# Front stage of a layer: modulation weights loaded and used in two channel halves, tokens turned by a scaled-identity product, first projection group split by halves

## What was changed

- `w_ada`'s first columns are loaded in two passes over channel halves: for channels 0 to 511 the shift and scale columns of all eight row blocks, then the same for channels 512 to 1023. A half (512 channels, `c`) goes through product, evacuation, turning and `modT` by itself.
- Each token tile is turned as it lands, by a product with a diagonal matrix of its reciprocal norms, copied to `hT` unmodulated, and modulated there in place. The separate pass that scaled the tokens is gone, and the square root is taken tile by tile.
- The first projection group keeps five banks open: all five tiles over channels 0 to 511, with the second half's modulation products between them, then all five over the rest. Its weights come as two transfers.
- The 67 small writes of the bias rows on VectorE stand after unit 5, the history transposes before the second half of the group, and the `rest_rows` steps one unit later, but for the last.

```diff
-    REST_AFTER = [4 + 3 * k for k in range(KD)]
+    bank_of = lambda n: n if n < TILES else 2 * ((n - TILES) % 3)
+    BIAS_AFTER = TILES
+    REST_AFTER = [5, 8, 11, 14, 17, 20, 23, 25]
...
         def _(sp):
...
-            for k in range(KD):
-                sp.dma_start(homes[k], t["w_ada"][0, k * P:(k + 1) * P, 0:WA]).then_inc(a_in[k], 16)
+            def first_columns(c):
+                for k in range(KD):
+                    sp.dma_start(homes[c][k // 2][:, k % 2], t["w_ada"][0, k * P:(k + 1) * P, 0:WA].rearrange("p (w n) -> p w n", w=2)[:, :, c * WC:(c + 1) * WC]).then_inc(a_in[c][k // 2], 16)
+            def first_weights(c, done):
+                w = groups[0][1]
+                sp.dma_start(wring[:, 0, c * KC:(c + 1) * KC, 0:w], wv[:, c * KC:(c + 1) * KC, KV0:KV0 + w]).then_inc(done, 16)
...
-            weights(0)
+            first_columns(0)
+            first_weights(0, w0_in)
+            first_columns(1)
+            first_weights(1, w_in[0])
+            sp.dma_start(hist, ...)
             weights(1)
             weights(2)
...
         def _(act):
+            def root_mean(i):
+                ...  Square with accum_out, then Sqrt, of tile i
+            def take_turned(i):
+                act.wait_ge(xT_ps, i + 1)
+                src = PS[:, 2 * (i % 2) + 1, 0:KC * ROWS[i]]
+                nc.scalar.copy(hT[:, KC:KD, i * P:i * P + ROWS[i]], src.rearrange("p (k n) -> p k n", k=KC)).then_inc(hx_a, 1)
+            for c in range(2):
+                act.wait_ge(a_ps, (c + 1) * KD)
+                for j in range(2, 4):
+                    nc.scalar.copy(rowsA[c][:, j * 256:(j + 1) * 256], PS[strip(j), 5, c * 256:(c + 1) * 256]).then_inc(row_a, 1)
+                act.wait_ge(modT_ok, 2 * c + 2)
+                act.wait_ge(hx_v, TILES)
+                for k in range(c * KC, (c + 1) * KC, 2):
+                    nc.scalar.activation(hT[:, k, 0:SEQ], hT[:, k, 0:SEQ], ACT.Identity, scale=modT[:, 1, k, 0:1], bias=modT[:, 0, k, 0:1]).then_inc(hT_a, 1)
...
         def _(dve):
+            def scaled_identity(i):
+                ...
+                V.tensor_scalar(diag[0:r, i, 0:r], m.ident[0:r, 0:r], ssq[0:r, 2, i:i + 1], None, ALU.mult).then_inc(dg_ok, 1)
+            def prompt(k):
+                V.tensor_scalar(hT[:, k, 0:SEQ], hT[:, k, 0:SEQ], modT[:, 1, k, 0:1], modT[:, 0, k, 0:1], ALU.mult, ALU.add).then_inc(hT_v, 1)
+            for c in range(2):
+                ...  rows out, modT of the half, prompt(c * KC + 1), prompt(c * KC + 3), the sampled tokens
...
+                if n == BIAS_AFTER:
+                    bias_rows()
...
         def _(pe):
+            def turn(i):
+                ...
+                for k in range(KD):
+                    dst = PS[:, 2 * (i % 2) + k // KC, k % KC * r:(k % KC + 1) * r]
+                    last = MM(dst, xt(i)[0:r, k * P:(k + 1) * P], diag[0:r, i, 0:r], start=True, stop=True)
+            for i in range(TILES):
+                turn(i)
+            pe.wait_ge(cT_ok, 1)
+            for q in range(KD // 2):
+                first_rows(0, q)
+            turn_rows(0)
+            pe.wait_ge(w0_in, 16)
...
+            for i in range(TILES):
+                first_products(i, 0)
+                if i < KD // 2:
+                    first_rows(1, i)
+            turn_rows(1)
+            ...  history and conv-weight transposes
+            pe.wait_ge(w_in[0], 16)
+            for i in range(TILES):
+                first_products(i, 1)
```

More of the change, by code:

```diff
@@ L117, in stage_front @@
     c_in, v_in, rb_in = sem("c_in"), sem("v_in"), sem("rb_in")
-    a_in = [sem(f"a_in{k}") for k in range(KD)]
+    a_in = [[sem(f"a_in{c}_{q}") for q in range(KD // 2)] for c in range(2)]
     b_in, bb_in = [sem(f"b_in{k}") for k in range(2)], sem("bb_in")
@@ L122, in stage_front @@
     rb_ok, rb_out, pchain, masks = sem("rb_ok"), sem("rb_out"), sem("m_pchain"), sem("masks")
-    x_in, sq, rt, rc, xn_ok, xT_ps, hT_a, hT_v = [sem(f"x_in{i}") for i in range(TILES)], sem("sq"), sem("rt"), sem("rc"), sem("xn_ok"), sem("xT_ps"), sem("hT_a"), sem("hT_v")
-    w_in = [sem(f"w_in{i}") for i in range(3)]
+    x_in, sq, rt, rc, dg_ok, xT_ps, hT_a, hT_v = [sem(f"x_in{i}") for i in range(TILES)], sem("sq"), sem("rt"), sem("rc"), sem("dg_ok"), sem("xT_ps"), sem("hT_a"), sem("hT_v")
+    hx_a, hx_v, by_ok = sem("hx_a"), sem("hx_v"), sem("by_ok")
+    w_in, w0_in = [sem(f"w_in{i}") for i in range(3)], sem("w0_in")
     z_ps, z_v, z_a, dch = sem("z_ps"), sem("z_v"), sem("z_a"), sem("p_dch")
@@ L147, in stage_front @@
     LAST_A = max(n for n, u in enumerate(units) if u[0] != QG and own[n] == "a")
-    HIST_AFTER = 1
-    REST_AFTER = [4 + 3 * k for k in range(KD)]
+    bank_of = lambda n: n if n < TILES else 2 * ((n - TILES) % 3)
+    BIAS_AFTER = TILES
+    REST_AFTER = [5, 8, 11, 14, 17, 20, 23, 25]
     ROWS_AFTER = REST_AFTER[-1] + 2
+    KC = KD // 2
+    WC = KC * P
     strip = lambda j: slice(32 * j, 32 * j + NSEQ)
@@ L173, in stage_front @@
         flat = lambda a: a[:, :, :].rearrange("p a b -> p (a b)")
-        junk = flat(hT)[:, 0:D]
-        rowsA = flat(hT)[0:NSEQ, D:D + WA]
         mix = flat(m.mixT)
+        junk = mix[:, 0:D]
+        rowsA = [mix[32:32 + NSEQ, (1 + c) * D:(2 + c) * D] for c in range(2)]
+        diag = flat(m.qT)[:, 0:TILES * P].rearrange("p (i n) -> p i n", n=P)
         rrow = mix[0:H, D:D + 2 * RB_W].rearrange("p (v w) -> p v w", v=2)
         rowsB = mix[:, D + 2 * RB_W:2 * D + 2 * RB_W].rearrange("p (q n) -> p q n", q=2)
-        homes = [flat(m.xc)[:, k * WA:(k + 1) * WA] for k in range(3)] + [flat(m.z)[:, k * WA:(k + 1) * WA] for k in range(3)] + [spare[:, k * WA:(k + 1) * WA] for k in range(2)]
+        pair = lambda a, q: a[:, q * 4 * WC:(q + 1) * 4 * WC].rearrange("p (k w n) -> p k w n", k=2, w=2)
+        homes = [[pair(spare, 0), pair(spare, 1), pair(flat(m.xc), 0), pair(flat(m.xc), 1)],
+                 [pair(flat(m.xc), 2), pair(flat(m.z), 0), pair(flat(m.z), 1), pair(flat(m.z), 2)]]
         slotB = [m.raw[:, 0], spare]
@@ L187, in evacuate @@
             c, w, chan = groups[g]
-            b = 2 * (n % 3)
+            b = bank_of(n)
             if chan:
@@ L209, in evacuate @@
                 copy(dst, src).then_inc(done, 1)
-        BANK = [0, 1, 2, 3, 4, 1, 3, 5]
         @block.sync
@@ L235, in rest @@
                 if k == 0:
-                    sp.wait_ge(xT_ps, KD + 1)
+                    sp.wait_ge(xT_ps, TILES)
                 elif k == 1:
@@ L241, in rest @@
                 sp.dma_start(slotB[k % 2], t["w_ada"][0, k * P:(k + 1) * P, WA:]).then_inc(b_in[k % 2], 16)
-            sp.dma_start(m.pt[:, :], t["page_table"].rearrange("b p -> (b p)").unsqueeze(0)).then_inc(pt_in, 16)
-            weights(0)
+            first_columns(0)
+            first_weights(0, w0_in)
+            first_columns(1)
+            first_weights(1, w_in[0])
+            sp.dma_start(hist, t["state_conv"][0].rearrange("b j c -> (b j) c")).then_inc(hist_in, 16)
+            sp.dma_start(convw, t["conv_w"][0]).then_inc(hist_in, 16)
             weights(1)
             weights(2)
-            sp.dma_start(hist, t["state_conv"][0].rearrange("b j c -> (b j) c")).then_inc(hist_in, 16)
-            sp.dma_start(convw, t["conv_w"][0]).then_inc(hist_in, 16)
+            sp.dma_start(m.pt[:, :], t["page_table"].rearrange("b p -> (b p)").unsqueeze(0)).then_inc(pt_in, 16)
             for j in range(4):
@@ L324, in _ @@
             pool.wait_ge(rb_ok, 2 * (BUCKETS + 1) + 1)
-            pool.wait_ge(z_ps, 1)
+            pool.wait_ge(z_ps, 2 * TILES)
             pool.dma_start(m.rb_dram.ap().rearrange("v h w -> h v w"), rrow[:, :, :]).then_inc(rb_out, 16)
@@ L346, in _ @@
             nc.scalar.activation(crow, crow, ACT.Silu).then_inc(silu_ok, 1)
-            act.wait_ge(dch, 1)
-            for i in range(TILES):
+            act.wait_ge(const, 1)
+            def root_mean(i):
                 r = ROWS[i]
@@ L352, in _ @@
                 act.wait_ge(sq, i + 1)
[L353 to L366, removed]
+                nc.scalar.activation(ssq[0:r, 1, i:i + 1], ssq[0:r, 0, i:i + 1], ACT.Sqrt, scale=1.0 / D, bias=m.eps[0:r, 0:1]).then_inc(rt, 1)
+            def take_turned(i):
+                act.wait_ge(xT_ps, i + 1)
+                src = PS[:, 2 * (i % 2) + 1, 0:KC * ROWS[i]]
+                nc.scalar.copy(hT[:, KC:KD, i * P:i * P + ROWS[i]], src.rearrange("p (k n) -> p k n", k=KC)).then_inc(hx_a, 1)
+            root_mean(0)
+            for i in range(1, TILES):
+                root_mean(i)
+                take_turned(i - 1)
+            take_turned(PT)
+            for c in range(2):
[6 more added lines that the diff above has]
+                    nc.scalar.activation(hT[:, k, 0:SEQ], hT[:, k, 0:SEQ], ACT.Identity, scale=modT[:, 1, k, 0:1], bias=modT[:, 0, k, 0:1]).then_inc(hT_a, 1)
+            act.wait_ge(dch, 1)
             for n, (g, i) in enumerate(units):
@@ L378, in _ @@
             V = nc.vector
```

(172 more changed lines are left out.)

## What the kernel has to compute

```python
def rmsnorm(x, g):
    xf = x.astype(F32)
    y = xf * lax.rsqrt(jnp.mean(xf * xf, axis=-1, keepdims=True) + EPS)
    return (y * g.astype(F32)).astype(x.dtype)

def modulation(c, lp):
    mod = jax.nn.silu(c) @ lp['w_ada'] + lp['b_ada']        # 1024 x 6144
    return jnp.split(mod[:, None, :], 6, axis=-1)           # sh1, sc1, g1, sh2, sc2, g2

def modulate(x, g, shift, scale):
    return rmsnorm(x, g) * (1 + scale) + shift

def split_projection(h, lp):
    z = h @ lp['w_in']                                      # 1024 x 3368
    ...

def layer_prompt(x, c, lp, rel_bias):
    sh1, sc1, g1, sh2, sc2, g2 = modulation(c, lp)
    h = modulate(x, lp['norm_mix_g'], sh1, sc1)
    q, ck, cv, sk, sv, wk, wv, gl, qkv_raw, bl, al, dg = split_projection(h, lp)
    ...
```

## Where the time went without the edit

| what | before |
|---|---|
| median of 3 runs | 1107.31 us (1107.17 to 1109.0) |
| span of the profiled execution | 1107.3 us |
| TensorE (PE) busy | 970.3 us, 88% of the span |
| VectorE / ScalarE / GpSimd busy | 439.6 / 311.4 / 268.0 us |
| mean granted TensorE clock | 0.928 of full speed |
| HBM over the span | 257 GB/s |

### One profiled run, no edit

The page is one execution under the profiler, slowest core; times in us unless marked ns, Lnnn a source line. Parts: engine busy times, 40 slices in busy tenths (PEclk is TensorE's granted clock), DMA queues, the critical chain, the costliest instruction groups (busy, mean ns, idle before and its releaser), DMA issues. The chain is left out here.

```text
span 1107.3 us, 20429 instructions
## 1 busy us (share of the span) xinstructions
PE 970.3 (88%) x7999; PEld 633.5 (57%) x7999; DVE 439.6 (40%) x898; ACT 311.4 (28%) x706; POOL 268.0 (24%) x397
## 2 busy tenths in 40 slices
PE   2899999998899989999899998994799888778866
PEld 0556777776656768887456664454455444444432
DVE  3210000013655257785578761456322222222216
ACT  5100000002564123233467641110132222222222
POOL 6000000241002056800356432000233333333310
PEclk9799999999998899999899998995799888989888
DMA  9995346133900030000744246909499999999944
GB/s 328 356 351 198 139 153 146 31 100 85 321 4 7 1 46 3 4 4 7 189 112 127 69 158 179 339 25 349 146 382 395 394 375 365 374 390 378 372 158 170
DMA packets 86869, 214.00 MB, mean 193 GB/s; under 512 B 31477, under 2 KB 54701, under 8 KB 71086
## 3 DMA queue, kind: packets, MB, share of 16 engines
q1 hardware_dynamic: 73874, 188.93, 48.7%
q0 software_dynamic: 10144, 20.47, 5.8%
q10 hardware_dynamic: 2756, 3.27, 0.9%
HBM read 254.83 MB, written 29.75 MB: 257 GB/s over the span
## 5 line engine op out<-in xcount | busy, mean ns | idle before, releaser
L2287 POOL DMA_INDIRECT ys_dram<-late,ids x49 | 45.3, 923 | 179.8 <-ACT late L2485 175.9
L514 PE MATMUL PS<-hT,wring 128*128 128x288 f32 x256 | 83.5, 408 | 0.0
L515 PE MATMUL PS<-hT,wring 128*128 128x288 f32 x256 | 83.0, 406 | 0.0
L2659 DVE COPY mixT<-PS 128x128 f32<-128x128 f32 x49 | 14.3, 291 | 172.3 <-PE PS L2396 100.0
L2377 PE MATMUL PS<-ring,mixT 128*64 128x256 f32 x304 | 72.4, 393 | 5.7 <-DVE mixT L2645 4.5
L2281 POOL DMA_INDIRECT mixT<-h_dram,ids x49 | 46.5, 950 | 112.5 <-DVE ids L2626 90.2
L2378 PE MATMUL PS<-ring,mixT 128*64 128x256 f32 x304 | 72.5, 393 | 0.0
L2377 PEld LDWEIGHTS PS<-ring,mixT 128*64 128x64 f32 x304 | 42.9, 144 | 36.0 <-issue 13.7
L2311 PE MATMUL PS<-late,mixT 128*128 128x512 f32 x128 | 57.7, 611 | 1.8 <-PEq L2713 1.8
L565 POOL DMA_DIRECT2D late<-in_cache_cmp_k_dram x32 | 17.2, 537 | 172.1 <-issue 172.1
L514 PEld LDWEIGHTS PS<-hT,wring 128*128 128x128 f32 x256 | 48.2, 190 | 16.7 <-issue 2.1
(11 more groups left out here) (542 smaller groups left out, 2169.6 us busy)
## 6 DMA issues: line engine op xcount, KB each, us to landing
ring<-in_expert_w_gate_dram SPq DMA_DIRECT2D x25, 1024.0 KB
ring<-in_expert_w_up_dram SPq DMA_DIRECT2D x25, 1024.0 KB
ring<-in_expert_w_down_dram SPq DMA_DIRECT2D x25, 1024.0 KB
late<-in_w_ada_dram SPq DMA_DIRECT2D x8, 2048.0 KB
late<-in_expert_w_gate_dram SPq DMA_DIRECT2D x8, 1024.0 KB
late<-in_expert_w_up_dram SPq DMA_DIRECT2D x8, 1024.0 KB
late<-in_expert_w_down_dram SPq DMA_DIRECT2D x8, 1024.0 KB
mod_r<-in_expert_w_gate_dram SPq DMA_DIRECT2D x8, 1024.0 KB
```

The lines of the kernel that those rows point to most:

```text
L514: MM(PS[:, b, 0:HALF], lhs, hT[:, k, 0:HALF], **s)
L515: last = MM(PS[:, b + 1, 0:HALF], lhs, hT[:, k, HALF:NTOK], **s)
L2287: pool.indirect_dma_start(m.ys_dram.ap(), bass.IndirectOffsetOnAxis(ap=ids[:, 1, j:j + 1], axis=0), yr[:, n % 2, :], None, bounds_check=LA ...
```

## Forecast, written ahead of the run

Front stage bound by transfers of tokens and eight 1 MB `w_ada` blocks, then a serial tail; starting on half the columns ends the first group near 61 us against 71, 10 us earlier: 1097.5 us, range 1094 to 1102.5.

## Measured

Change in run time: -0.37%.

The changed kernel took 1103.06 us (median; 1101.63 to 1105.5) against 1107.17 us in the runs beside it: ratio 0.9963, 95% interval 0.9948 to 0.9978. It is faster by some 4 us, where 10 were forecast, and lies just outside the stated range.

What follows compares the result with a forecast made beforehand.

Steps and rivals of the forecast that it cites:

- first half and second modulation products done: In the first projection group: first half, interleaved with the second half's modulation products, was to end near 46.5 us.
- second half begins: In the first projection group: a second tail, partly hidden behind the history transposes, was to cost 2 us before it.
- group done, next group begins: First projection group: after 12.3 us more for the second half it was to end near 61 us, against 71 before.
- 1.5 us lost to the low clock as in the first stretch: First half of the first projection group: clock loss of 1.5 us, read from 12.17 against 10.91 us in the old kernel.
- The start "near 29": First projection product: with half the columns (4 MB) in near 25 us and a shorter half tail, it starts near 29.
- the tail behind them: Between modulation products and first projection product: the half tail was to be shorter than the old 36.8 to 40.1 us.
- The modulation products between the tiles: Second half's modulation products, run interleaved with the group's first half: half of about 7 us.
- the five tiles' first halves: First projection group: four tiles of 5.45 us and 2.7 for the small one, 24.5 in all, 12.3 a half.
- the group's own work: First projection group: 24.5 us of products in all; the rest of the stage full on TensorE, same work 10 us earlier.
- bias rows on VectorE: Some 10 us of VectorE work, moved behind unit 5, was to fit between two of that unit's evacuations.
- later stages that neither gave nor took: After the front stage: later stages begin at a barrier, after the same stage work done 10 us earlier.
- The stated way to no gain: Front stage: slow 2 KB row pieces and ScalarE table reloads at each tile make TensorE wait twice; then about 1109 us.

## Looking back

### Why the gain was half of the forecast

The main cause is TensorE's clock. The change moved the first projection product from 43.94 to 30.35 us, but split the group in two, with a thin stretch ahead of each half, in which TensorE has little to do. In the profiled execution the first half began at the 1.2 GHz level, and the second fell to it about 1 us after its start. With ten small products of the identity added in the first wait, nothing else changed, the granted clock stayed at 1.00 through both, the group ended at 61.2 us instead of 66.1, and the next stage began at 260.0 instead of 264.9: 9.9 us ahead of the kernel before (269.8), where the change alone is 4.9 ahead. Of the difference 4.4 us are the two clock losses; 0.46 us was there before the added products, as the modulation products began that much earlier.

That these 9.9 us meet the forecast of 10 is in part luck. The forecast had put 1.5 us down for the clock, and none was lost there; in return the start came 0.9 us later than forecast, and the first half of the group, with modulation products between its tiles, took 16.8 us where 15.8 had been put. Over all runs less comes back than in the profiles: with the wait filled the median lies 6.6 us below that of the kernel before (1101.32 against 1107.88).

Step by step:

| step | forecast | measured | with the wait filled |
|---|---|---|---|
| first projection product | near 29 us | 30.35 | 29.89 |
| first half and second modulation products done | 46.5 | 49.9 | 46.7 |
| second half begins | 48.5 | 52.09 | 48.87 |
| group done, next group begins | near 61 | 66.09 | 61.17 |

- "1.5 us lost to the low clock as in the first stretch" is the term that failed. It was read from the kernel before, where the clock stood at 0.50 from 40 us on, under the serial tail, and only the last 3 us lay on the group. After the change it fell near 29.3, right ahead of the products, and the first four took 5.62 us at 1.2 GHz instead of 2.90: 2.7 lost. The second half was given no loss at all and lost 1.7 (12.57 against 10.88 us for its 128-token tiles). Together 4.4 us instead of 1.5. Ahead of the first fall stood waits of 1.06 us on VectorE and 1.49 us on ScalarE, with 0.66 us of small transposes between them. The Trainium skill (page "TensorE: Matmul & The Clock Gate", section "HAM oscillation — how this bites in real kernels") describes such a pattern for longer waits, on transfers between groups of products, each group then starting cold. The trace agrees in kind for these waits on ScalarE and VectorE.
- The start "near 29", reckoned from transfers, was 1.35 us early. What came late was the end of the first half's modulation products, at 27.2 us; the tail behind them took 3.15 us, and less than 3.3 had been put. In the profiled execution no transfer held these products: TensorE turned tiles from 14.2 to 23.5 us with one break of 0.9 behind VectorE's scaled identity, and then ran the products through. The transfers were close behind: with the wait filled and the second wait's work reordered as well, TensorE came to the products 0.46 us earlier and waited until 25.83 us for the last quarter of the columns (forecast: near 25). Leaving the row norms out did not move the first projection product (30.32 us), but there the clock stood at 0.50 while tiles were turned, so what the norms cost stays open.
- The modulation products between the tiles cost 3.9 us (four times 0.98, as from 32.72 to 33.70 with the wait filled) where 3.5 were put, and the five tiles' first halves 12.9 where 12.3 were put: a minor part.
- What held: the group's own work, TensorE full from the next group to the stage's end (20.00 of 20 us in each window from 60 to 260), bias rows on VectorE without a wait of TensorE behind them, and later stages that neither gave nor took: 837.7 us after the front stage against 837.5.
- The stated way to no gain (short row pieces that transfer much slower, and a function table reloaded at each tile) did not come. ScalarE loaded the square-root table once, at 7.2 us. The shorter row pieces came at 377 to 389 GB/s in the windows from 14 to 28 us, where whole rows had 414 to 422, but in the profile of the change no product waited for them.

Evidence from the other side: with real work put into the second wait (a tile's first-half products held back) and the history transposes moved behind the second tile, the clock stayed at 1.00 through the second half and the next stage began at 261.6 us, although the first half still lost 1.4 us. That kernel took 1100.05 us (ratio to the kernel before 0.9922, 0.9899 to 0.9945); with the first wait filled as well it took 1100.39 us (0.9928, 0.9910 to 0.9946). Both intervals lie below that of the change alone (0.9948 to 0.9978), if only just.

Open: why filling the first wait alone also took away the second fall, with the second thin stretch as before; so a thin stretch by itself does not explain the second fall. Open too is how much of the whole time the filler alone saves over many runs: its ratio is 0.9950 against 0.9963 for the change alone, and the intervals (0.9931 to 0.9970 and 0.9948 to 0.9978) overlap. No median reaches the forecast gain of 10 us: the best is 7.8 us below the kernel before. Each kernel has one profile, so how long the low stretches were in the other runs is not shown.

### What to carry to other kernels

When a change starts the matmuls earlier or splits them, look at what TensorE does in the few microseconds ahead of each new start, and take the clock of that stretch from the new order of work, not from the old trace. Where a serial tail of ScalarE and VectorE stands between, hold back some independent products to fill it, or put in small ones that nobody reads; here either kept the clock at 1.00 through the products behind. And when a wait for transfers is taken away, ask which engine's own work stands next in line: here TensorE's turning of tiles did, with the transfers only a little ahead of it.

### What the runs showed of the hardware that was not expected

- How long the clock stays low differs between executions of the same order of work: the same four products after the same wait took 5.62 us in two kernels and 4.32 in another.
- A thin stretch need not bring a fall: small transposes that filled 1.75 us of 2.2 were followed by a mean clock of 0.62 over the next 4.5 us in one kernel, and 1.74 us of them by a clock of 1.00 in another. TensorE had been busy without a break for some 20 us before in both, in the first kernel for 5.65 us of it at a clock of 0.50.
- In the first 14 us the row of the granted clock says 1.00 while products take nearly twice as long: tile 0 took 3.78 us to turn from 10.09 us on in the changed kernel, tile 3 2.05 us from 19.60 on, for the same sixteen records.
